# A transformer block with gathered experts: own places for the first two rows, copies one row later, and single heads split between VectorE and ScalarE

## The chip, the core and the metric

The kernel runs on one core of a Trainium2 chip. The metric is the device time of one execution in microseconds (us); lower is better. All data is float32.

## The reference

Two transformer blocks over 512 tokens of width 1024. The part around the change is the expert retrieval (PEER) at the end of the first block, and the attention of the second:

```python
def peer(h, w_query, sub_keys, u_experts, v_experts):
    def chunk(xc):                                  # 128 tokens
        qh = (xc @ w_query).reshape(128, 8, 256)    # 8 heads
        s1 = einsum('thd,hnd->thn', qh[..., :128], sub_keys[:, 0])
        s2 = einsum('thd,hnd->thn', qh[..., 128:], sub_keys[:, 1])
        v1, i1 = top_k(s1, 16); v2, i2 = top_k(s2, 16)
        cand = v1[..., :, None] + v2[..., None, :]  # 256 sums
        vs, ci = top_k(cand, 16)
        idx = i1[ci // 16] * 128 + i2[ci % 16]      # of 16384 experts
        g = softmax(vs)
        z = einsum('td,thkd->thk', xc, u_experts[idx])
        return einsum('thk,thkd->td', gelu(z) * g, v_experts[idx])
...
def second_block(x, ...):
    # projection; per-head norms of q and k; rope on the first group
    # group 0: 8 single query heads over 2 key heads
    # group 1: 4 pairs, softmax(s1) - lam * softmax(s2), with a relative bias
    # output projection, then a squared-relu MLP of width 4096
```

Ahead of it the first block has windowed and neighbourhood attention and its output projection.

## The kernel before

The program is written by engine: for each there is one list of instructions in the order of the code, and semaphores between them. Nothing reorders it. TensorE is PE in the rows, VectorE DVE, ScalarE ACT, GpSimd POOL, SyncE SP.

**The gather.** 128 tokens lie on the partitions; each has 8 x 16 = 128 experts, so there are 4 x 128 = 512 rows n. Row n is one indirect DMA of GpSimd (line 624) that fetches for each of the 128 tokens one expert's `u` and `v`, 2 x 1024 words a token, 1.05 MB in all, into `ring[n % 6]`. Then, for row n:
- VectorE multiplies `u` with the token's state and sums into `z` (`dot`, line 2138),
- ScalarE takes gelu of `z`, multiplies it with the gate, and spreads the weight over a diagonal, `diag` (`weight_row`, lines 1493 to 1502),
- TensorE multiplies `diag` with `v` and adds to the tile's sum in PSUM (`weighted_row`, line 964, two matmuls of 128x512). For the rows in `ROWS_DVE` VectorE does this instead (`add_row`, lines 2117 and 2120, two operations), into another bank, which `fold` adds to the result.

A ring place is free for row n when row n-6 has both its `z` and its product; GpSimd waits for these. The ring's first places lie on the first block's output weights, so row 0 waits for that projection too.

**What runs beside it.** In each pass of the loop over n every engine takes one step of `stream`, unless n is in `PAUSE`. The stream's first part (`choose`) finds the experts in 16 groups u of 20 steps each, group u of the tables `QUERY_AT`, `TURN_AT`, `SCORE_AT` and so on: TensorE multiplies queries (line 880, weights `w_q`, four matrices that SyncE loads, line 471), ScalarE copies, VectorE picks the largest. `LEAD` = 8 steps and one group are done ahead of row 0. The stream's second part projects tiles 0 to 2 for the second block (line 918; 40 steps a tile). `after_gather(i)` adds tile i's sum to the residual. `HEADS_AT` names the rows from which tile i's heads are squared, summed, rooted and normed (`heads_behind`: ScalarE line 1475, VectorE line 2047, a ScalarE table load to the root and one back). `PLACE_AT` names the rows at which TensorE turns a tile's keys or queries (line 667, from `rqk`), and at which ScalarE and VectorE copy what was turned (`kTb`, `qTb`; lines 1506, 1510, 2143, 2147).

**The second attention.** `UNITS2` are 48 units (i, g, h): for each tile a pair (g = 1) and two singles (g = 0, heads j and j+4), four times; in the last tile the four pairs come first. In step u the engines take: TensorE the scores of u (a pair's alone, two singles' together), the turning of unit u-2, the values of u-3 (line 1063); VectorE the maxima of u, the joining of pair u-1 (line 2228), the copy of single u-2 (`place2`, line 2234); ScalarE the exponentials of u (line 1556) and the copy of pair u-2 (line 1571). Three places `probTb` take the copies in turn.

## Time and profile before

| | us |
|---|---|
| median of 3 runs | 2253.18 |
| lowest, highest | 2252.62, 2261.78 |
| the profiled execution | 2264.02 |
| its span, first to last instruction | 2262.2 |

| engine | busy us | share of the span |
|---|---|---|
| TensorE, matmuls | 2024.7 | 90% |
| VectorE | 1361.9 | 60% |
| ScalarE | 868.7 | 38% |
| GpSimd | 896.1 | 40% |

The profile comes from one execution. Busy times overlap, and a share is a mean over parts of the program with different limits. An indirect DMA's busy time on GpSimd is that of its issue. The two records of a matmul of 128x512 in float32 count as two matmuls.

### The profile page before, as it was taken

What the parts mean: (1) busy time and instruction counts of PE and PEld (TensorE: products, weight loads), DVE (VectorE), ACT (ScalarE), POOL (GpSimd) and SP (SyncE); (2) the same over time, 40 slices, a digit from 0 to 9 for tenths busy, and PEclk for the clock granted to TensorE, in tenths of its full rate; (3) what the DMA queues carried; (4) which work ended last, traced back from release to release, by engine and by line L of the source; (5) the groups of instructions that cost most, each with busy time, mean ns of one, the idle gap of its engine ahead of it and who ended that gap; (6) DMA issues with size and microseconds to landing.
All of it is one profiled execution on the core that took longest, in us unless ns stands there. A gap on an engine that the chain in (4) does not pass through costs nothing. (4 is left out here: it accounts for less than half of the span.)

```text
span 2262.2 us, 21666 instructions
## 1 busy us (share of the span) xinstructions
PE 2024.7 (90%) x6748; PEld 1115.8 (49%) x6748; DVE 1361.9 (60%) x3090; ACT 868.7 (38%) x2265; POOL 896.1 (40%) x621
## 2 busy tenths in 40 slices
PE   7999999999888989888678799978789999999999
PEld 5787543333333333333233334333235566888887
DVE  6334457777777777787566666774446564433432
ACT  2453324444445444444233335443334332421321
POOL 0792024676555666656245654446720100000000
PEclk9999999999999999999899999999999899999999
DMA  9544249999999999999999999999962002323321
GB/s 378 178 143 154 89 173 401 421 420 415 408 414 404 421 419 404 422 406 415 418 410 404 421 416 382 423 394 398 422 265 108 1 1 87 100 94 103 96 100 56
DMA packets 120292, 655.13 MB, mean 290 GB/s; under 512 B 11096, under 2 KB 29552, under 8 KB 49392
## 3 DMA queue, kind: packets, MB, share of 16 engines
q0 software_dynamic: 73728, 536.90, 57.8%
q1 hardware_dynamic: 43504, 111.51, 13.6%
q10 hardware_dynamic: 2944, 5.33, 0.6%
q8 instruction: 53, 0.87, 0.2%
q14 instruction: 63, 0.52, 0.1%
HBM read 651.60 MB, written 2.10 MB: 289 GB/s over the span
## 5 line engine op out<-in xcount | busy, mean ns | idle before, releaser
L964 PE MATMUL bank<-ring,diag 128*128 128x512 f32 x1940 | 951.7, 619 | 191.6 <-ACT diag L1502 184.4
L624 POOL DMA_INDIRECT ring<-in_uv,idx x512 | 757.5, 1479 | 574.9 <-PE bank L964 266.5
L2138 DVE CUSTOM_DVE_ANT_0 zjunk<-ring,h 128x1024 bf16<-128x1024 f32 x512 | 627.0, 1225 | 374.8 <-DMA ring<-in_uv,idx 371.6
L964 PEld LDWEIGHTS bank<-ring,diag 128*128 128x128 f32 x1940 | 351.1, 193 | 731.5 <-ACT diag L1502 435.6
L1493 ACT ACTIVATE zg<-z 128x1 f32<-128x1 f32 x512 | 103.4, 202 | 688.6 <-DVE z L2138 688.2
L1502 ACT ACTIVATE diag<-ident,weight 128x128 f32<-128x128 f32 x485 | 194.6, 401 | 15.8
L2308 DVE TENSOR_TENSOR ml_lo<-mlp_raw,ml_hi 128x2048 fp32r<-128x2048 f32 x32 | 73.4, 2293 | 114.5 <-ACT ml_hi L1625 114.5
L567 POOL TENSOR_SCALAR stats<-stats 128x1 f32<-128x1 f32 (+2 forms) x19 | 4.7, 249 | 331.9 <-ACT slot L1583 112.7
L880 PE MATMUL bank<-w_q,h2T 128*128 128x512 f32 x256 | 128.5, 592 | 1.8 <-ACT h2T L1392 1.8
L1625 ACT ACTIVATE ml_hi<-mlp_raw 128x2048 fp32r<-128x2048 f32 x32 | 61.1, 1909 | 121.8 <-PE bank L663 107.6
L661 PE MATMUL bank<-hTm_hi,ml_hi 128*128 128x512 f32 (+2 forms) x272 | 103.7, 381 | 1.6 <-DVE hTm_lo L2303 1.6
L663 PE MATMUL bank<-hTm_hi,ml_lo 128*128 128x512 f32 (+2 forms) x272 | 103.1, 379 | 0.0
L662 PE MATMUL bank<-hTm_lo,ml_hi 128*128 128x512 f32 (+2 forms) x272 | 103.1, 379 | 0.0
L661 PE MATMUL bank<-ml_hi,u_hi 128*128 128x512 f32 x256 | 99.6, 389 | 0.0
L662 PE MATMUL bank<-ml_lo,u_hi 128*128 128x512 f32 x256 | 99.6, 389 | 0.0
L663 PE MATMUL bank<-ml_hi,u_lo 128*128 128x512 f32 x256 | 99.6, 389 | 0.0
L918 PE MATMUL bank<-w_kvb,hTb 128*128 128x512 f32 (+1 forms) x192 | 80.6, 536 | 0.0
L880 PEld LDWEIGHTS bank<-w_q,h2T 128*128 128x128 f32 x256 | 48.6, 190 | 62.8 <-issue 60.8
L1496 ACT ACTIVATE weight<-zg,gate 128x1 f32<-128x1 f32 x256 | 75.4, 294 | 8.3
L1496 ACT ACTIVATE weight<-zg,late 128x1 f32<-128x1 f32 x256 | 75.3, 294 | 8.3
L1258 ACT ACTIVATE prob<-prob,nm 128x257 f32<-128x257 f32 (+3 forms) x64 | 33.4, 522 | 98.2 <-DVE nm L1805 98.1
L918 PEld LDWEIGHTS bank<-w_kvb,hTb 128*128 128x128 f32 x192 | 37.7, 197 | 41.5 <-issue 40.8
(251 smaller groups left out, 2700.4 us busy)
## 6 DMA issues: line engine op xcount, KB each, us to landing
ada_w<-in_w_ada SPq DMA_DIRECT2D x24, 1024.0 KB
mlp_raw<-in_w_up SPq DMA_DIRECT2D x16, 1024.0 KB, 5.5
mlp_raw<-in_w_down SPq DMA_DIRECT2D x16, 1024.0 KB, 5.0
win_raw<-in_w_in SPq DMA_DIRECT2D x9, 1024.0 KB, 6.8
w_q<-in_w_query SPq DMA_DIRECT2D x8, 1024.0 KB, 9.2
ring<-in_uv,idx POOLq DMA_INDIRECT x512
w_kvb<-in_w_in SPq DMA_DIRECT2D x8, 640.0 KB
x<-in_x SPq DMA_DIRECT2D x8, 512.0 KB, 12.6
```

The costliest lines, as they stand in the source:

```text
L624: e.indirect_dma_start(ring[n % RING], None, a["uv"], bass.IndirectOffsetOnAxis(ap=idx[i][:, j:j + 1], axis=0)).then_inc(s[f"d_ring{n % RI ...
L661: e.matmul(out_ap, lhs[0], rhs[0], start=first, stop=False)
L662: e.matmul(out_ap, lhs[0], rhs[1], start=False, stop=False)
L663: return e.matmul(out_ap, lhs[1], rhs[0], start=False, stop=end)
L880: last = e.matmul(bank[4], h2T[:, k, :], w_q[u % 4][k // 4][:, k % 4, :], start=(k == 0), stop=(k == 7))
L918: t = e.matmul(bank[project_bank(c)][:, 0:hi - lo], hT2[i][:, k, :], weights2(i, g, k), start=(k == 0), stop=(k == 7))
L964: t = e.matmul(bank[2 * (i % 2) + half], diag[added_by_pe(n) % 4], ring[n % RING][:, 1024 + 512 * half:1536 + 512 * half], start=(j == 0), ...
L1493: e.activation(zg[:, j:j + 1], z[:, j:j + 1], ACT.Gelu_apprx_tanh).then_inc(s["a_z"], 1)
L1496: e.activation(weight[:, j:j + 1], zg[:, j:j + 1], ACT.Copy, scale=gate_w[i][:, j:j + 1]).then_inc(s["a_w"], 1)
L1502: e.activation(diag[d % 4], ident, ACT.Copy, scale=weight[:, j:j + 1]).then_inc(s["a_d"], 1)
L2138: e.tensor_tensor_reduce(out=zjunk, in0=ring[n % RING][:, 0:1024], in1=h2[:, i, :], scale=1.0, scalar=0.0, op0=ALU.mult, op1=ALU.add, accu ...
L2308: e.tensor_tensor(ml_lo[c % 2], mlp_raw[c % 3], ml_hi[c % 2].bitcast(F32), ALU.subtract).then_inc(s["v_ml"], 1)
```

## The change

It has six parts.

1. Rows 0 and 1 go to `first_rows`, two places at 156 and 164 KB, where the fourth query matrix `w_q[3]` is put later. They wait for the end of the first attention alone; row 2 has the old waits. SyncE loads `w_q[3]` only after rows 0 and 1 have `z` and product.
2. `DELAY` = 2: groups 1 to 15 of the chooser, and all behind them in the stream, come two steps later.
3. `PAUSE` has ten more rows, 383 to 401 by two; `ROWS_DVE` has 377, 380 and 444 in addition; tile 2 is folded at row 382, not 378, tile 3 at 470, not 453.
4. `HEADS_AT` is moved from rows 402, 418, 437 to 404, 421, 450.
5. `PLACE_AT` is moved from rows 446 to 456, two apart, to 456 to 475, three apart with seven between 465 and 472; and ScalarE and VectorE copy a turned group one row after TensorE turned it.
6. In the second attention ScalarE copies the singles with head 0 to 3 as well; VectorE keeps 4 to 7.

```diff
+BY_ACT2 = [g == 1 or h < 4 for i, g, h in UNITS2]
+PLACE2 = [sum(b == BY_ACT2[u] for b in BY_ACT2[:u]) for u in range(len(UNITS2))]
...
-PAUSE = (*range(131, 138), *range(259, 266))
-ROWS_DVE = (*range(317, 377, 3), *range(402, 440, 6))
-FOLD_AT = {378: 2, 453: 3}
+PAUSE = (*range(131, 138), *range(259, 266), *range(383, 402, 2))
+ROWS_DVE = (*range(317, 381, 3), *range(402, 450, 6))
+FOLD_AT = {382: 2, 470: 3}
...
-HEADS_AT = {402: 0, 418: 1, 437: 2}
-PLACE_AT = {446: (16, 0), 448: (0, 0), 450: (16, 1), 452: (0, 1), 454: (16, 2), 456: (0, 2)}
+HEADS_AT = {404: 0, 421: 1, 450: 2}
+PLACE_AT = {456: (16, 0), 459: (0, 0), 462: (16, 1), 465: (0, 1), 472: (16, 2), 475: (0, 2)}
...
+        first_rows = [tile(f"first_row_{n}", 156 + 8 * n, 2048) for n in range(2)]
...
+        def row(n):
+            return first_rows[n] if n < 2 else ring[n % RING]
...
             for n in range(1, 4):
+                if n == 3:
+                    q.wait_ge(s["v_z"], 2)
+                    q.wait_ge(s["p_acc"], 2)
                 for half in (0, 1):
                     load_query(n, half)
...
                 if n == 0:
+                    q.wait_ge(s["p_o"], NU)
+                if n == 2:
                     q.wait_ge(s["p_out"], 8)
                     q.wait_ge(s["v_x1"], 12)
...
-                if n in PLACE_AT:
-                    lo, i = PLACE_AT[n]
+                if n - 1 in PLACE_AT:
+                    lo, i = PLACE_AT[n - 1]
                     (place_keys if lo else place_queries)(i)
...
             def place2(u):
                 q.wait_ge(s["p_t2"], u + 1)
                 q.wait_ge(s["p_o2"], u - 2)
+                q.wait_ge(s["p_pr2"], 18)
...
-                if 0 <= u - 2 < n_u and UNITS2[u - 2][1]:
+                if 0 <= u - 2 < n_u and BY_ACT2[u - 2]:
                     place2(u - 2)
```

The order on GpSimd at the start of the gather, before and after (the two instructions ahead are the root of tile 2's norm):

```order
L569 TENSOR_TENSOR stats<-stats,neg_half 128x1
L624 DMA ring_0<-in_uv,idx_0 128x2048
L624 DMA ring_1<-in_uv,idx_0 128x2048
L624 DMA ring_2<-in_uv,idx_0 128x2048
L624 DMA ring_3<-in_uv,idx_0 128x2048
```

```order
L581 TENSOR_TENSOR stats<-stats,neg_half 128x1
L638 DMA first_row_0<-in_uv,idx_0 128x2048
L638 DMA first_row_1<-in_uv,idx_0 128x2048
L638 DMA ring_2<-in_uv,idx_0 128x2048
L638 DMA ring_3<-in_uv,idx_0 128x2048
```

Only the targets of the first two rows differ; the place in the order is the same.

The order on ScalarE at the first two turned groups, before and after (three instructions make a row's weight; `kTb` and `qTb` take what TensorE turned):

```order
L1502 ACTIVATE diag_2<-ident,weight 128x128
L1506 ACTIVATE kTb<-bank4 128x4x128
L1493 ACTIVATE zg<-z 128x1
L1496 ACTIVATE weight<-zg,late 128x1
L1502 ACTIVATE diag_3<-ident,weight 128x128
L1493 ACTIVATE zg<-z 128x1
L1496 ACTIVATE weight<-zg,late 128x1
L1502 ACTIVATE diag_0<-ident,weight 128x128
L1510 ACTIVATE qTb<-bank4 128x4x128
```

```order
L1514 ACTIVATE diag_2<-ident,weight 128x128
L1518 ACTIVATE kTb<-bank4 128x4x128
L1505 ACTIVATE zg<-z 128x1
L1508 ACTIVATE weight<-zg,late 128x1
L1514 ACTIVATE diag_3<-ident,weight 128x128
L1505 ACTIVATE zg<-z 128x1
L1508 ACTIVATE weight<-zg,late 128x1
L1514 ACTIVATE diag_0<-ident,weight 128x128
L1505 ACTIVATE zg<-z 128x1
L1508 ACTIVATE weight<-zg,late 128x1
L1514 ACTIVATE diag_1<-ident,weight 128x128
L1522 ACTIVATE qTb<-bank4 128x4x128
```

Between the two copies there are now three row weights, not two, and the groups come ten rows later. What the copy stands behind is seen on TensorE, whose order there is, before and after (`ring_1` to `ring_5` are the places of the rows, `rqk_0` holds the tile's keys and queries, banks 2 and 3 take the rows' products):

```order
L964 MATMUL bank2<-ring_1,diag_2 128x512
L964 MATMUL bank3<-ring_1,diag_2 128x512
L667 MATMUL bank4<-ident,rqk_0 128x128 x4
L667 MATMUL bank7<-ident,rqk_0 128x128
L964 MATMUL bank2<-ring_2,diag_3 128x512
L964 MATMUL bank3<-ring_2,diag_3 128x512
L964 MATMUL bank2<-ring_3,diag_0 128x512
L964 MATMUL bank3<-ring_3,diag_0 128x512
L667 MATMUL bank4<-ident,rqk_0 128x128 x4
L667 MATMUL bank7<-ident,rqk_0 128x128 x4
```

```order
L978 MATMUL bank2<-ring_5,diag_1 128x512
L978 MATMUL bank3<-ring_5,diag_1 128x512
L681 MATMUL bank4<-ident,rqk_0 128x128 x4
L681 MATMUL bank7<-ident,rqk_0 128x128
L978 MATMUL bank2<-ring_0,diag_2 128x512
L978 MATMUL bank3<-ring_0,diag_2 128x512
L978 MATMUL bank2<-ring_1,diag_3 128x512
L978 MATMUL bank3<-ring_1,diag_3 128x512
L978 MATMUL bank2<-ring_2,diag_0 128x512
L978 MATMUL bank3<-ring_2,diag_0 128x512
```

Before, TensorE turned the keys behind the product of the row with `diag_2`, and ScalarE's copy stood directly behind that same `diag_2`. Now the turn stands behind the product with `diag_1`, and the copy on ScalarE still behind `diag_2`, which is one row later.

The order on ScalarE at the start of the second attention, before and after (`probb` are exponentials, from `probb` for a pair and from a bank for a single; `probTb` is the copy of what TensorE turned, bank 5 or 6):

```order
L1556 ACTIVATE probb_0,rs<-probb_0,nm 128x512
L1556 ACTIVATE probb_1,rs<-probb_1,nm 128x512
L1556 ACTIVATE probb_2,rs<-bank2,nm 128x512
L1556 ACTIVATE probb_3,rs<-bank3,nm 128x512
L1571 ACTIVATE probTb_0<-bank5 128x512
L1556 ACTIVATE probb_4,rs<-probb_4,nm 128x512
L1556 ACTIVATE probb_5,rs<-probb_5,nm 128x512
L1556 ACTIVATE probb_0,rs<-bank2,nm 128x512
```

```order
L1568 ACTIVATE probb_0,rs<-probb_0,nm 128x512
L1568 ACTIVATE probb_1,rs<-probb_1,nm 128x512
L1568 ACTIVATE probb_2,rs<-bank2,nm 128x512
L1568 ACTIVATE probb_3,rs<-bank3,nm 128x512
L1584 ACTIVATE probTb_0<-bank5 128x512
L1568 ACTIVATE probb_4,rs<-probb_4,nm 128x512
L1568 ACTIVATE probb_5,rs<-probb_5,nm 128x512
L1584 ACTIVATE probTb_1<-bank6 128x512
L1568 ACTIVATE probb_0,rs<-bank2,nm 128x512
```

The copy of the single with head 0 now stands on ScalarE behind the exponentials of the next pair (`probb_4`, `probb_5`).

## Rows read from the trace of the kernel before

**Rows 1.** Page, the span in 40 equal slices: GB/s moved by the DMA.

```profile
GB/s 378 178 143 154 89 173 401 421 420 415 408 414 404 421 419 404 422 406 415 418 410 404 421 416 382 423 394 398 422 265 108 1 1 87 100 94 103 96 100 56
```

**Rows 2.** Stretches: window, us, busy (count) of PE, PEld, DVE, ACT, POOL; PEclk, DMA, GB/s.

```profile
345.00:365.00 20.00, 20.00 (x47) 8.84 (x46) 12.70 (x40) 7.19 (x24) 8.67 (x9) 0.99 0.95 360
...
365.00:380.00 15.00, 13.66 (x34) 5.34 (x32) 12.19 (x32) 6.55 (x21) 9.35 (x7) 1.00 1.01 425
...
1350.00:1380.00 30.00, 28.49 (x73) 12.61 (x72) 19.95 (x35) 18.16 (x45) 13.86 (x11) 1.00 0.97 380
...
1390.00:1420.00 30.00, 25.99 (x65) 12.39 (x64) 24.17 (x47) 14.69 (x41) 14.81 (x12) 0.94 0.97 385
...
1470.00:1480.00 10.00, 8.94 (x20) 3.25 (x18) 4.18 (x7) 4.27 (x12) 6.81 (x6) 1.00 0.96 366
...
1510.00:1550.00 40.00, 31.77 (x86) 13.79 (x85) 23.99 (x44) 15.41 (x49) 14.46 (x14) 0.96 0.96 364
...
1560.00:1650.00 90.00, 71.93 (x147) 24.62 (x146) 44.92 (x73) 32.33 (x108) 71.21 (x37) 1.00 1.01 422
...
1697.00:1897.00 200.00, 191.36 (x902) 115.27 (x901) 116.88 (x289) 72.95 (x168) 17.11 (x22) 0.92 0.12 44
...
1897.00:2257.00 360.00, 358.43 (x1610) 296.33 (x1609) 129.99 (x115) 100.25 (x101) 0.74 (x2) 1.00 0.27 90
```

**Rows 3.** Timeline, gather start: start, us, engine, line, operation, count [idle <- releaser].

```profile
287.24 3.10 SPq L471 DMA_DIRECT2D w_q<-in_w_query  x6
...
323.55 0.54 POOL L569 TENSOR_TENSOR stats<-stats,neg_half 128x1 f32<-128x1 f32 x1
...
327.89 1.20 POOL L624 DMA_INDIRECT ring<-in_uv,idx  x1 [3.80 <-issue]
...
337.67 1.28 ACT L1493 ACT_TABLE_LOAD   x1
...
339.99 6.40 PE L964 MATMUL bank<-ring,diag 128*128 128x512 f32 x8 [2.96 <-ACT diag L1502]
...
344.56 1.41 POOL L624 DMA_INDIRECT ring<-in_uv,idx  x1 [6.78 <-PE bank L964]
```

**Rows 4.** Timeline of TensorE beside the projection of tile 2.

```profile
1341.00 1.02 PE L918 MATMUL bank<-w_qb,hTb 128*128 128x512 f32 x2
...
1341.86 1.88 PE L964 MATMUL bank<-ring,diag 128*128 128x512 f32 x4
...
1343.58 1.02 PE L918 MATMUL bank<-w_qb,hTb 128*128 128x512 f32 x2
```

**Rows 5.** Timeline at the first head group of tile 0.

```profile
1389.60 1.40 DVE L2117 TENSOR_SCALAR bank<-ring,weight 128x512 f32<-128x512 f32 x2
...
1391.82 1.06 ACT L1475 ACTIVATE slot<-rqk 128x1024 f32<-128x1024 f32 x1 [3.94 <-DVE late L2047]
...
1393.78 3.45 PE L964 MATMUL bank<-ring,diag 128*128 128x512 f32 x4 [2.48 <-ACT diag L1502]
```

**Rows 6.** Timeline at a turned group of queries.

```profile
1507.23 1.04 PE L667 MATMUL bank<-ident,rqk 128*128 128x128 f32 x8
...
1507.87 0.60 ACT L1510 ACTIVATE qTb<-bank 128x512 f32<-128x512 f32 x1 [2.51 <-PE bank L667]
...
1509.37 1.98 PE L964 MATMUL bank<-ring,diag 128*128 128x512 f32 x4 [1.10 <-ACT diag L1502]
```

**Rows 7.** Timeline of the second attention; last line, TensorE's waits: us, count, longest.

```profile
1714.93 0.59 ACT L1571 ACTIVATE probTb<-bank 128x512 f32<-128x512 f32 x1
...
1718.20 0.69 DVE L2234 COPY probTb<-bank 128x512 f32<-128x512 f32 x1
...
1718.94 0.18 ACT L1556 ACTIVATION_READ_ACCUMULATOR probb<-probb,nm 128x1 f32 x1
...
1720.39 1.00 PE L1063 MATMUL bank<-vb,probTb 128*128 128x64 f32 x8
...
PE bank L667 <- DVE probb L2228: 6.5, 8, 2.3
```

## Prediction of the time after

> **What bounds the kernel now.** I read the page first, its bandwidth line over 40 slices [rows 1]. The reader is to see that from slice 7 to slice 29 the DMA moves 382 to 423 GB/s almost without a dip, while on either side it does not. So the span has three parts with different limits: a start of some 325 us, the gather of 512 expert rows from 328 us into the 30th slice, and a tail of 600 us. Next, the table of stretches [rows 2]. From 1560 to 1650 us, where nothing but rows and their products runs, the rate is 422 GB/s; a row is 1.05 MB, so 2.48 us. The gather is paid in bytes: time is lost where the rate falls under 422, because a place of the ring came free too late, or where other bytes are moved in between. The same table gives the tail: TensorE 191.36 us busy of the 200 from 1697 to 1897 us, at a mean clock of 0.92, and after that 358.43 of 360 at full clock, which this change doesn't touch.
>
> So I price the change in DMA time during the gather, and in TensorE's waits during the second attention. The loss of a stretch is its length times (1 - rate/422).
>
> **Part 1, places of their own for rows 0 and 1.** Before, row 0 is issued at 327.89 us, when the projection's last matmuls have freed the ring's first place. GpSimd ends its root (323.55 + 0.54) at 324.1, so now rows 0 and 1 go out from about 324.4, some 3.5 us earlier [rows 3]. Who gains by that? Row 6 is the first to reuse a ring place, and its wait is on row 0's product as before, although row 0 no longer stands there. That product (339.99 us) follows ScalarE's table load at 337.67, which stands behind the query group 1 on ScalarE, and that behind TensorE's projection; nothing of that chain is moved. Row 6 is issued at 344.56 in both kernels. I take a gain of 0.
>
> What is paid: the fourth query matrix (two of the six loads in the SyncE row [rows 3], 1024 KB each) used to land before row 0, with the DMA idle afterwards. Its place is now held by rows 0 and 1, and the load waits for their second product, so it runs at about 347 us, inside the gather. 2.10 MB at 425 GB/s (365 to 380 us [rows 2]) are 4.9 us. From 345 to 365 us the rate was 360 GB/s, so 20 us x (1 - 360/425) = 3.1 us of it fall into gaps. Net +1.9 us; the bounds are 0 (all of it in gaps) and +4.9 (none). Behind that wait on SyncE stand only the loads of the second block's weights, which wait for query 15 some 700 us later.
>
> The Trainium skill's page "DMA: Bandwidth & Descriptors", section "Issuing engines are not separate DMA queues", says that loads issued by different engines interleave on the same 16 DMA engines, and that issuing from several saves only issue time. Read strictly, that speaks against this edit: the load would cost its full 4.9 us and the total below would come to 2247; the 360 GB/s row says that part of it finds room.
>
> **Part 2, the chooser two steps later.** The same work in other rows. The need is not close: group u is ready about row 20u + 2 and wanted from row 32u. VectorE no longer stands behind score group 1 before its second dot product, which helps nobody, since ScalarE is behind the same group. I take 0; a collision made or avoided costs about as much as the one from 1390 to 1420 us, 2.6 us (below), so +/-2.6.
>
> **Part 3, ten pauses between rows 383 and 401, and 30 rows on VectorE in place of 27.** On TensorE a projection step takes 0.86 us (1341.00 to 1341.86) and a row 1.72 (1341.86 to 1343.58), together 2.58 against 2.48 for the DMA [rows 4]: here TensorE is the bound. From 1350 to 1380 us it is busy 28.49 of 30 and the rate is 380 GB/s [rows 2]: 30 x (1 - 380/422) = 3.0 us lost. With every second step paused the mean is 2.15 us a row, and the loss should mostly go. The ten steps come back in rows 436 to 447, at 2.58 a row: 10 x 0.1 = 1.0 us at most. The three rows that VectorE takes over free 3 x 1.72 = 5.2 us of TensorE and cost VectorE two operations each, 1.40 us a row by the pair at 1389.60 [rows 5], 4.2 us in all, hidden behind the DMA (if that cover is gone, 4.2). I take -2.0 us, bounds -3.0 and 0.
>
> **Part 4, the head groups at rows 404, 421 and 450.** Before, group 0's first sum fell behind VectorE's added row: pair at 1389.60, sum behind it, ScalarE idle 3.94 us, TensorE 2.48 us [rows 5], and when it came back it was at half clock (four records 3.45 us, against 1.88 in [rows 4]). The stretches lose 30 x (1 - 385/422) = 2.6 us and 10 x (1 - 366/422) = 1.3 us [rows 2]. In the new tables groups 0 and 2 no longer meet an added row, but the two table loads and ScalarE's wait for the first sum remain. I take -2.3 of the 3.9; bounds 0 and -3.9.
>
> **Part 5, turned groups copied a row later.** This is the clearest wait in the trace [rows 6]. TensorE turns a group at 1507.23, right behind a row's product; ScalarE, which stands at the copy, idled 2.51 us for it, and the next row's weight stands behind the copy, so TensorE then idles 1.10 us. There are six such groups, two rows apart. From 1510 to 1550 us the rate is 364 GB/s: 40 x (1 - 364/422) = 5.5 us. Copied a row later, the turn has been done for most of a row when ScalarE arrives, and only the copies (0.60 us) are left; they are three rows or more apart. I take -4.5; bounds -1 and -5.5. What is late next is again the DMA.
>
> **Part 6, ScalarE copies singles 0 to 3.** 16 copies leave VectorE (0.69 us) for ScalarE (0.59) [rows 7]. The moved copy is the one at 1718.20, ended 1718.89; VectorE then waits for TensorE anyway, so the path doesn't notice. On ScalarE it now stands behind both exponentials of the next pair, the second ending with its read at 1719.12: done at 1719.7 and so 0.8 us later. The values that need it start at 1720.39: 0.7 us to spare. Only where VectorE is loaded with the output work does the copy matter: TensorE waits 6.5 us in all for the combined pair, 8 times [rows 7]. Three such places at 0.7 us give -2. Bounds: -8 (the 6.5 and one fall of the clock) and +4.
>
> **Sum.** +1.9 + 0 - 2.0 - 2.3 - 4.5 - 2.0 = -8.9 us. The profiled execution took 2264.0 us with a span of 2262.2; it would be 2255.1. It is the slowest of what is shown; against the median of the runs, 2253.2, I forecast 2244.3.
>
> **Rivals.**
> (a) Slower than before. If the values that need the moved copy start earlier than in [rows 7], each copy is exposed: 16 x 0.8 = 13 us in place of -2, total 2244.3 + 15 = 2259. It decides where a single's values start less than 0.8 us after the old copy's end; the row shows 1.5. Against it too: ScalarE is busy only 72.95 of 200 us [rows 2]. Chance 0.1.
> (b) The debt comes back. The ten steps that were moved push heads and turned groups together in rows 436 to 475, and parts 3 to 5 bring 2 us rather than 8.8: 2251. For it: VectorE is at 24.17 of 30 in such a stretch. Chance 0.2.
> (c) The second attention gains 8 us, because shorter waits keep the clock up: the mean of 0.92 over 200 us is 16 us of missing clock. 2238. Chance 0.15.
> (d) The early rows do start the stream 3.5 us earlier, and the query load is hidden: 2244.3 - 3.5 - 1.9 = 2239. The issue of row 6 speaks against it. Chance 0.08.
> The forecast has the rest, 0.47.
>
> **Numbers.** Predicted 2244 us. The range takes in (b), (c), (d) and the bounds of the forecast's terms, and leaves out most of (a): 2235 to 2257. A measurement of this kernel tells about 0.5% from no change, 11.3 us: faster is below 2241.9, which is (c), (d) and about a quarter of the forecast: 0.34. Slower, above 2264.4, needs (a) with lost clock on top: 0.06. The rest, 0.60.
>
> **What would show it.** Part 1: rows 0 and 1 issued near 324.4, row 6 near 344.6, the matrix landing after 347, and the rate from 345 to 365 us near 420. Parts 3 to 5: the stretch of rows 384 to 480 shorter by 7 to 9 us, no idle time on ScalarE before the turned copies. Part 6: VectorE's wait before its first maximum longer by 0.7 us, and no wait of TensorE for the ScalarE copy. Row 6 issued at 341, or values waiting for ScalarE, would make me wrong.

## The result and the profile after

| | before | after |
|---|---|---|
| median of 20 executions each, us | 2261.38 | 2251.45 |
| lowest, highest | 2251.73, 2265.98 | 2248.41, 2262.68 |
| ratio of the two | | 0.9968 (0.9956 to 0.9979) |
| the profiled execution, its span | 2264.02, 2262.2 | 2252.75, 2250.6 |

The kernel is faster by 0.32%, some 7 us. Two more comparisons, in other jobs, gave 0.9979 (0.9961 to 0.9997) and 0.9973 (0.9951 to 0.9994).

One thing in the times has to be seen first. The executions of one kernel fall into two groups with a gap between them. Of the 20 of before, 6 lie from 2251.7 to 2255.7 and 14 from 2260.5 up. The three runs that I was shown had two of the lower group in them, so their median of 2253.2 stood for the smaller group, and the profile (2264.0) came from the larger. Below, "the upper group" is the executions above 2256.5 us.

The page after, its bandwidth line (40 slices as in [rows 1]):

```profile
GB/s 377 179 147 147 97 148 391 421 417 414 415 412 413 421 416 404 418 420 403 418 418 411 421 417 399 403 414 415 416 301 109 1 1 94 94 95 109 94 96 57
```

The slices that held 382 and 394 before hold 399 and 414; the one between them fell from 423 to 403, and the gather's first full one from 401 to 391. The stretches of [rows 2], same columns, after:

```profile
345.00:365.00 20.00, 17.23 (x40) 7.27 (x39) 8.43 (x26) 4.64 (x16) 7.92 (x8) 1.00 0.95 384
...
1350.00:1380.00 30.00, 27.08 (x64) 11.61 (x63) 19.79 (x34) 17.05 (x42) 13.99 (x12) 0.94 0.97 378
1390.00:1420.00 30.00, 26.13 (x60) 11.31 (x61) 24.34 (x46) 14.90 (x40) 16.01 (x12) 1.00 1.01 412
1470.00:1480.00 10.00, 8.84 (x22) 3.80 (x21) 4.96 (x9) 3.59 (x12) 5.44 (x6) 1.00 0.97 365
1510.00:1550.00 40.00, 33.48 (x90) 14.54 (x89) 29.09 (x57) 20.31 (x56) 24.04 (x17) 0.96 1.01 416
1697.00:1897.00 200.00, 191.43 (x936) 116.95 (x935) 110.91 (x272) 81.68 (x186) 17.88 (x24) 0.97 0.13 45
```

Five things are to be read here. The turned groups' stretch went from 364 to 416 GB/s and the head group's from 385 to 412: there parts 4 and 5 did what they were to do. The stretch from 1350 to 1380 us didn't move (380, now 378), although TensorE is busy 1.4 us less: part 3 did nothing there. The stretch from 1470 to 1480 us, which the prediction put down to the head group of tile 2, has 365 where it had 366. The start went up only from 360 to 384. And in the second attention TensorE is as busy as before (191.4 of 200), while its mean clock rose from 0.92 to 0.97, and the span ends 8 us nearer to the gather's end (597.8 us behind the last row's issue, before 605.7).

What stands ahead of the stretch from 1470 to 1480 us on GpSimd, before (with ScalarE's first wait for the head group) and after:

```profile
1469.64 0.94 POOL L624 DMA_INDIRECT ring<-in_uv,idx  x1 [4.27 <-DVE z L2138]
...
1481.58 1.06 ACT L1475 ACTIVATE slot<-rqk 128x1024 f32<-128x1024 f32 x1 [3.90 <-DVE late L2047]
```

```profile
1469.25 1.01 POOL L638 DMA_INDIRECT ring<-in_uv,idx  x1 [4.26 <-issue]
```

In both kernels a row is issued 4.3 us late ahead of this stretch. Before, the head group's wait of 3.90 us comes only at its end, at 1481.6 us.

The start of the gather, after; the answer to [rows 3]:

```profile
323.27 0.54 POOL L581 TENSOR_TENSOR stats<-stats,neg_half 128x1 f32<-128x1 f32 x1
324.13 2.07 POOL L638 DMA_INDIRECT first_row<-in_uv,idx  x1 [0.32 <-issue]
...
339.71 6.34 PE L978 MATMUL bank<-first_row,diag 128*128 128x512 f32 x8 [2.96 <-ACT diag L1514]
344.28 1.02 POOL L638 DMA_INDIRECT ring<-in_uv,idx  x1 [6.77 <-PE bank L978]
346.12 0.80 SPq L480 DMA_DIRECT2D w_q<-in_w_query  x2
```

Row 0 goes out at 324.1 and row 6 at 344.3, as in before (344.6); the query matrix is issued at 346.1, inside the gather.

ScalarE's waits ahead of the six copies (us in all, times, longest), before from 1490 to 1560 us, and after from 1490 to 1590 us, since its last two copies stand at 1570 and 1576 us:

```profile
ACT qTb L1510 <- PE bank L667: 8.5, 3, 3.1
ACT kTb L1506 <- PE bank L667: 7.5, 3, 2.5
```

```profile
ACT kTb L1518 <- PE bank L681: 3.5, 3, 2.6
ACT qTb L1522 <- PE bank L681: 1.4, 1, 1.4
```

The waits ahead of the six copies, 16.0 us in all, are down to 4.9. The first four copies wait 0.8 us together; the last two, those of tile 2, wait 2.65 and 1.40 us. The prediction had named idle time ahead of a turned copy as something that would make it wrong, and of this there is a rest (2.0 us in all in each of the two repeats of the changed kernel).

TensorE's waits in the second attention, 1697 to 1897 us, before (the other one is the last of [rows 7]) and after:

```profile
PE bank L1032 <- ACT probb L1556: 2.1, 2, 1.2
```

```profile
PE bank L681 <- DVE probb L2244: 6.7, 8, 2.7
PE bank L1046 <- ACT probb L1568: 1.2, 1, 1.2
PE bank L1075 <- ACT probTb L1584: 0.6, 1, 0.6
```

The wait for the joined pair, from which I took 2 us, is 6.7 us where it was 6.5. Of the two waits for ScalarE's exponentials, 2.1 us together, one is left, of 1.2 us; and there is a new one of 0.6 us for a copy by ScalarE.

### The profile page after: what moved, and what is told of

It is laid out like the page before. It is cut to its first block and busy times, and to the rows that moved or that the text cites. A ratio compares the mean times of both kernels' runs of the same rounds, so it can differ in the third digit from the quotient of the medians.

```text
span 2250.6 us, 21649 instructions
## 1 busy us (share of the span) xinstructions
PE 2013.1 (89%) x6736; PEld 1110.5 (49%) x6736; DVE 1356.7 (60%) x3080; ACT 876.2 (39%) x2278; POOL 908.4 (40%) x621
## 5 line engine op out<-in xcount | busy, mean ns | idle before, releaser
L978 PE MATMUL bank<-ring,diag 128*128 128x512 f32 x1920 | 938.4, 617 | 188.4 <-ACT diag L1514 187.3
L638 POOL DMA_INDIRECT ring<-in_uv,idx x510 | 766.7, 1503 | 555.8 <-PE bank L978 246.3
L978 PEld LDWEIGHTS bank<-ring,diag 128*128 128x128 f32 x1920 | 345.7, 192 | 718.2 <-ACT diag L1514 441.5
```

Source lines behind the costliest of these rows:

```text
L638: e.indirect_dma_start(row(n), None, a["uv"], bass.IndirectOffsetOnAxis(ap=idx[i][:, j:j + 1], axis=0)).then_inc(s[f"d_ring{n % RING}"], 16)
L978: t = e.matmul(bank[2 * (i % 2) + half], diag[added_by_pe(n) % 4], row(n)[:, 1024 + 512 * half:1536 + 512 * half], start=(j == 0), stop=(j ...
```

## The experiments

Each run is one edit of before or after; a few are the same kernel again. Its times were taken beside runs of the kernel before, and its trace was read at the same four points. The table has for each the rows' issue times on GpSimd (line 638 or its like) as differences, and the tail, from the last row's issue to the end of the span. All in us.

| kernel | part 1 | parts 3, 4 and new places | copy a row later | part 6 | rows 6 to 32 | 32 to 384 | 384 to 511 | tail |
|---|---|---|---|---|---|---|---|---|
| before | | | | | 65.9 | 917.5 | 328.5 | 605.7 |
| before_a | | | | | 66.5 | 914.2 | 327.9 | 606.1 |
| before_b | | | | | 66.0 | 915.7 | 328.2 | 597.4 |
| only_singles | | | | x | 66.0 | 915.1 | 330.9 | 609.7 |
| only_first_rows | x | | | | 69.9 | 916.2 | 330.0 | 597.7 |
| only_late_copy | | | x | | 66.8 | 915.4 | 324.8 | 596.9 |
| only_tables | | x | | | 66.4 | 915.2 | 323.1 | 609.3 |
| no_late_copy | x | x | | x | 69.8 | 916.0 | 325.5 | 609.6 |
| no_singles | x | x | x | | 69.2 | 916.4 | 321.3 | 596.5 |
| no_singles_again | x | x | x | | 69.3 | 914.3 | 323.4 | 609.9 |
| no_first_rows | | x | x | x | 65.3 | 914.3 | 320.4 | 597.7 |
| after | x | x | x | x | 69.5 | 914.1 | 324.9 | 597.8 |
| after_again | x | x | x | x | 69.6 | 914.8 | 320.7 | 596.4 |
| after_third | x | x | x | x | 69.8 | 914.5 | 320.8 | 609.8 |
| singles_last_tile | x | x | x | last tile | 69.5 | 915.0 | 321.7 | 608.7 |
| singles_first_tiles | x | x | x | tiles 0 to 2 | 70.1 | 914.6 | 320.5 | 598.5 |
| no_pauses | x | all but the pauses | x | x | 69.4 | 914.4 | 320.6 | 597.0 |
| early_6_7 | x | x | x | x | 76.4 | 915.1 | 319.6 | 597.6 |
| early_no_singles | x | x | x | | 76.9 | 914.6 | 319.7 | 597.6 |
| early_no_pauses | x | all but the pauses | x | x | 77.4 | 912.2 | 321.2 | 597.5 |

Part 2 is in all but the three of before and the four named "only_". In the last three kernels row 6 itself is sent 10 us sooner, which makes their first stretch longer. Rows 32 to 384 take 915.6 us on the mean of the seven without part 2 and 914.8 on that of the first eight named "no_" or "after" with it (they spread over 3.3 and 2.3 us): part 2 can't be told from nothing.

**The parts alone.** First rows:

```diff
-            return ring[n % RING]
+            return first_rows[n] if n < 2 else ring[n % RING]
```

(with the waits of part 1; nothing else of the change)

> The kernel before with part 1 alone (places of their own for rows 0 and 1, the fourth query matrix loaded behind them). My step says +1.9 us, by the load inside the gather: row 6 issued at 344.5 and row 32 some 3.3 us later than in before, as in the changed kernel, and the 3 us still there at row 511. Rival: the debt is made good at the loads of the second block's weights (rows 272 to 320), so that row 511 is issued at 1656.5 +/- 1 and the whole is 0 +/- 1 us.

Measured: rows 6 to 32 take 69.9 us instead of 65.9 to 66.5, and nothing of it comes back by row 511; 1.0011 (0.9993 to 1.003) of before. The rival is out, and my +1.9 was about half of the cost.

Late copy:

```diff
-                if n in PLACE_AT:
-                    lo, i = PLACE_AT[n]
+                if n - 1 in PLACE_AT:
+                    lo, i = PLACE_AT[n - 1]
```

(on ScalarE and VectorE; the old `PLACE_AT`)

> The kernel before with only the second half of part 5: turned groups are still turned at rows 446 to 456, two apart, but copied one row later. My prediction puts -4.5 us on part 5. If the copy behind the turn was the cost: rows 448 to 464 are issued 4 us sooner than before (44.3 us there), DMA over the stretch above 400 GB/s, -3 to -5 us in all. If the cost was that the groups stand two rows apart and not where the copy stands: less than 1 us of it.

Measured: rows 384 to 511 in 324.8 against 328.2 in the mean of before's three traces, and against 329.1 with the two others of the old tables: 3.4 to 4.3 us less. 0.9993 (0.9974 to 1.0013). The DMA over the old stretch:

```profile
1510.00:1550.00 40.00, 33.33 (x84) 14.28 (x85) 23.77 (x39) 16.01 (x51) 18.92 (x16) 0.96 1.00 403
```

403 GB/s in place of 364 (364 to 384 in the five traces with the old tables and the old copy). ScalarE's waits ahead of the six copies, which are 16.0 us in each of those five, are 3.0:

```profile
ACT qTb L1517 <- PE bank L676: 3.0, 1, 3.0
```

The place of the copy made the waits. What they cost is less than the 3.4 to 4.3 us. Row 448 is issued at 1492.9 us, ahead of the first copy at 1500.0, and 2.0 of the 4.3 us lie in rows 384 to 448, which the copies can't touch. Rows 448 to 511 take 159.0 us against 161.4 on the mean of the five; but one of these five, before_a, has 158.6.

The tables without the late copy, from after and from before:

> The changed kernel with turned groups copied in the row in which they are turned, but still three rows and more apart. Theory A, the copy right behind the turn is what cost: from row 448 to row 480 4 to 5 us come back, row 511 near 1657. Theory B, groups two rows apart were the cost, and three apart are enough: row 511 within 1 us of the changed kernel's 1652.8.

> The kernel before with the new tables of parts 3, 4 and 5 (pauses, rows on VectorE, folds, head groups, places), the copies in the old row. I forecast -2.0 for part 3 and -2.3 for part 4, so 4.3 us less over rows 384 to 448, 166.9 us there before. The trace of the changed kernel shows 166.8 us there, which says 0: then row 448 is issued within 1 us of before, and the whole is the same as before within 0.1%.

Measured: no_late_copy 325.5 and 0.9996 (0.9972 to 1.0019), only_tables 323.1 and 0.998 (0.9962 to 0.9998); their mean is 4.8 less than the old tables' 329.1. Rows 448 to 511, where the turned groups act, take 160.1 and 159.5 us in these two, and 156.5 to 158.1, mean 157.2, in the ten kernels that have the tables and the late copy: copying later is worth 2.7 us there, less than either the 4 to 5 of theory A or my 4.5. Theory B is out, for three rows between the groups leave the waits as they were. The waits of no_late_copy:

```profile
ACT qTb L1522 <- PE bank L681: 8.7, 3, 3.3
ACT kTb L1518 <- PE bank L681: 7.8, 3, 2.8
```

That is 16.5 us, and in only_tables they are 18.2. What the tables save lies mostly ahead of any turned group: rows 384 to 448 take 164.5 us in these two against 167.7 with the old tables. Row 448 of only_tables was issued at 1491.3, 3.6 us before that of before, where I had expected no change from the trace of after.

The pauses:

```diff
-PAUSE = (*range(131, 138), *range(259, 266), *range(383, 402, 2))
+PAUSE = (*range(131, 138), *range(259, 266))
```

> The changed kernel without the ten pauses of part 3 (its VectorE rows and folds stay). My step gave the pauses and the rows together -2.0 us, for TensorE is the bound from 1350 to 1380 us. In the trace of the changed kernel the rate there is as low as before (378 GB/s), and behind ScalarE's table loads for tile 2's norm TensorE idles 1.86 us. If those loads are what holds the stretch, the pauses bring nothing: row 448 and row 511 are issued within 1.5 us of the changed kernel's (from row 32 on). If the step is right, row 416 comes 2 to 3 us later.

> early_6_7 (rows 6 and 7 sent early) without the ten pauses. early_6_7 took 11.3 us less than before from row 32 to row 511; the changed kernel 7.0 and 10.5 in two traces, no_pauses 11.1. If the pauses cost something, this one takes 13 us less or more; if they are worth nothing, 10 to 12.5; if they bring the 2 us of my step, under 10. The whole: 0.994 to 0.996 of before.

Measured: rows 384 to 511 in 320.6 without them, 324.9, 320.7 and 320.8 with them in the three traces of the changed kernel; on early_6_7 (below) 321.2 without and 319.6 with. 0.9991 (0.9966 to 1.0015) and 0.9979 (0.9951 to 1.0006). From row 32 to row 511, early_no_pauses takes 12.6 us less than before: just outside the band for "nothing" by that count, but only because rows 32 to 384, ahead of every pause, took 912.2. In the gather the pauses are worth nothing that these traces can tell (for the share of long executions see the table further down). ScalarE and TensorE in the trace of after suggest why:

```profile
1357.21 1.28 ACT L1476 ACT_TABLE_LOAD   x1
1358.50 0.29 ACT L1476 ACTIVATE stats<-stats,eps 128x1 f32<-128x1 f32 x1
1358.82 1.28 ACT L1505 ACT_TABLE_LOAD   x1
...
1361.13 2.75 PE L978 MATMUL bank<-ring,diag 128*128 128x512 f32 x4 [1.86 <-ACT diag L1514]
1363.66 1.92 PE L932 MATMUL bank<-w_qb,hTb 128*128 128x512 f32 x2
```

The norm of tile 2 takes ScalarE to the root's table and back, 1.28 us each. The row's weight is late by that, TensorE now stands idle for 1.86 us, and the projection step after it takes 1.92 us in place of 1.02, at half clock. The clock is not the same in every trace. After_again has the same wait, and the step behind it takes 1.02 us:

```profile
1365.83 1.98 PE L978 MATMUL bank<-ring,diag 128*128 128x512 f32 x4 [1.86 <-ACT diag L1514]
1367.65 1.02 PE L932 MATMUL bank<-w_qb,hTb 128*128 128x512 f32 x2
```

The trace of after has such falls of the clock at 1361 and at 1436 us (0.83 over the ten microseconds from 1357.9, 0.61 from 1436 to 1442); its two repeats have 1.00 at the same rows, and their rows 384 to 511 take 4 us less. The same two loads are in before. There TensorE was so far behind (28.49 of 30 us busy [rows 2]) that it waited 0.18 us. I took TensorE out of the way, and what came next was ScalarE. That these loads hold the rate is read from the rows; no run moved them. The Trainium skill's page "ScalarE: Activation LUTs", section "What ACT_TABLE_LOAD costs", has 1283 ns for a load, as here, and a further drain of 1380 ns; the rows show 0.01 us from the end of the first load to the next activation, so here the measured 1.28 decides.

**Part 6 and the two groups.**

```diff
-BY_ACT2 = [g == 1 or h < 4 for i, g, h in UNITS2]
+BY_ACT2 = [g == 1 for i, g, h in UNITS2]
```

(with the counts that the last copies are waited for with)

> The kernel before with part 6 alone (ScalarE copies the singles 0 to 3 of the second attention). Theory A, that the gain of the change comes from the gather: -2 us of the kernel before, the gather's last row issued where before issues it, the tail (last row's issue to the end, 605.7 us in the trace of before) at 604. Theory B, that it comes from TensorE's clock in the second attention, which in the trace of after is 0.97 against 0.92 over 200 us: -5 to -8 us, with a tail near 598 and a clock of 0.95 or more from the end of the gather to the output projection.

> The changed kernel with part 6 undone. Theory A: the gather's gain stays (last row issued near 1652.8, as in the changed kernel), so -5 to -7 us of the kernel before. Theory B: the tail goes back to 604 to 606 us and the clock there to 0.92, so -1 to -4 us of the kernel before.

Measured: only_singles 0.9987 (0.9969 to 1.0006), no_singles 1.0 (0.9982 to 1.0018). The tails contradict both theories taken plainly: 609.7 with part 6, 596.5 without. So the trace of one execution can't decide it; the falls of the clock in the tail have to be compared. In every trace it falls at about 16, 84 and 132 us after the last row's issue. In those with a tail of 597 none follows until the last few us; in those of 606 to 610 it falls again, at 146 and 201 us, and mostly at 260. Two executions of the changed kernel, which issue their last row at 1652.8 and 1652.6, show it. After (the second attention's last tile, its end, the MLP):

```profile
1782.80:1789.80 7.00, 5.21 (x23) 3.34 (x23) 4.38 (x12) 3.08 (x7) 0.74 (x2) 0.69 0.01 2
1796.80:1803.80 7.00, 5.77 (x26) 2.96 (x24) 4.62 (x12) 3.43 (x9) 2.23 (x3) 1.00 0.00 0
1852.80:1860.80 8.00, 8.00 (x48) 5.40 (x48) 3.48 (x7) 3.94 (x10) 1.24 (x3) 1.00 0.00 0
1909.80:1918.80 9.00, 9.00 (x42) 7.49 (x42) 5.41 (x6) 4.27 (x5) 0.00 (x0) 1.00 0.45 134
```

The same stretches of after_third:

```profile
1782.80:1789.80 7.00, 5.22 (x28) 3.89 (x28) 5.14 (x14) 3.08 (x7) 0.74 (x2) 0.78 0.01 2
1796.80:1803.80 7.00, 5.77 (x22) 3.19 (x21) 5.05 (x12) 2.66 (x7) 1.30 (x3) 0.75 0.00 0
1852.80:1860.80 8.00, 8.00 (x35) 6.13 (x35) 3.62 (x8) 3.34 (x8) 3.50 (x4) 0.64 0.00 0
1909.80:1918.80 9.00, 7.43 (x42) 7.39 (x42) 4.96 (x5) 3.75 (x5) 0.00 (x0) 0.68 0.34 100
```

The granted clock (third from the end) is 1.00 in the last three of the one and 0.75, 0.64 and 0.68 in the other, on the same code. Ahead of the fall at 132 us TensorE idles 1.79 us for the joined pair, and ahead of that at 146 us 1.23 us for ScalarE, in both. The difference of the two tails is 12.0 us, of the size of the distance between the groups. The clock accounts for it, as far as two digits tell. The two tails as a whole:

```profile
1652.80:2250.60 597.80, 578.63 (x2605) 424.64 (x2604) 258.89 (x431) 192.84 (x312) 21.34 (x29) 0.98 0.25 84
```

```profile
1652.60:2262.40 609.80, 589.62 (x2605) 433.25 (x2604) 258.46 (x431) 192.88 (x312) 21.31 (x29) 0.96 0.24 82
```

The missing clock is 597.8 x 0.02 = 12 us in the one and 609.8 x 0.04 = 24 us in the other.

The traces part earlier than at 146 us. Ten microseconds around the first fall, before_b (tail 597.4) and before_a (606.1):

```profile
1672.20:1682.20 10.00, 7.45 (x19) 3.86 (x20) 7.17 (x15) 1.19 (x2) 1.49 (x4) 0.83 0.99 374
```

```profile
1669.60:1679.60 10.00, 7.90 (x18) 4.06 (x19) 6.75 (x14) 1.19 (x2) 1.50 (x4) 0.66 0.99 392
```

The first fall lasts twice as long in the second. It is long, with 0.66 over such ten, in all eight traces with a long tail, and in two of the twelve with a short one: after and singles_first_tiles, which both have ScalarE's copies in tiles 0 to 2. Without these copies five of five long first falls were followed by a long tail, with them three of five.

Then only the share of the upper group can tell kernels apart, and it takes many executions:

> The changed kernel once more, beside the next two. In its first 20 executions 4 lay at 2257 us or more, 16 below; of the kernel before, 14 of 20 lay above 2260. The traces show why there are two groups: three falls of TensorE's clock in the tail are in all of them, and in some two or three more follow from 146 us after the last row's issue (tail 606 to 610 us instead of 597). Theory B (part 6 makes these further falls rarer): at most a third of the executions are in the upper group, and the mean is 4 us or more below that of no_singles_again. Theory C (the share in the upper group is chance, or belongs to the chip): the two means differ by 2 us or less.

> The changed kernel with part 6 undone, once more and on the same chip as after_again. Before, 8 of 12 executions were in the upper group. Theory B: more than half are again, mean 4 us or more above after_again. Theory C: as many as in after_again, means within 2 us.

> early_6_7 with part 6 undone. early_6_7 had none of 8 executions in the upper group (2244.1 to 2249.4). Theory B: without part 6 half of them fall into it, mean 2251 or more. Theory C: mean within 2 us of 2246.7. The gather is as in early_6_7, the last row's issue near 1645.

> The changed kernel, third time, as the reference of the two. 5 of its 32 executions so far lay above 2256, their mean is 2252.6. Again at most a third above 2256 if that share belongs to the kernel; about 60% if it was luck.

> The changed kernel in which ScalarE copies singles 0 to 3 only in the last tile, VectorE the others. If the last tile's copies are what makes the further falls of the clock (from 146 us after the last row) rarer, at most a third of the executions are in the upper group (above 2256) and the mean is within 2 us of after_third. If the earlier tiles' copies do it, more than half are there, and the mean is near that of the kernels without part 6, 2256 to 2257.

> The changed kernel in which ScalarE copies singles 0 to 3 in tiles 0 to 2 only. The opposite: if the last tile's copies do it, half or more of the executions lie above 2256; if the earlier tiles' do, at most a third.

| kernel | part 6 | in the upper group |
|---|---|---|
| before, five jobs | no | 94 of 152 |
| no_singles, no_singles_again | no | 15 of 24 |
| after, after_again, after_third | yes | 8 of 44 |
| singles_last_tile | last tile | 10 of 12 |
| singles_first_tiles | tiles 0 to 2 | 4 of 12 |
| only_first_rows, only_late_copy, only_tables | no | 25 of 36 |
| early_no_singles | no | 2 of 12, 4 by its own gap |
| only_singles, no_late_copy | yes | 9 of 24 |
| no_pauses, early_no_pauses | yes | 10 of 24 |
| no_first_rows, early_6_7 | yes | 0 of 16 |

The pair on one chip stands at 1 of 12 (after_again, mean 2252.2, 0.9979) against 7 of 12 (no_singles_again, mean 2256.1, 0.9986): 3.9 us, where theory B wanted 4. after_third has 3 of 12. singles_last_tile is at 1.0004 (0.9982 to 1.0026), singles_first_tiles at 0.9969 (0.9949 to 0.999). So part 6 works by making the further falls rarer, 18% in the changed kernel and 62% in before; over all kernels that have it whole 27 of 108, and 136 of 224 over those without. As far as 12 executions each can tell, it is the copies in tiles 0 to 2 that do it, ahead of the fall at 132 us, not those in the last tile, although the 0.8 us wait that vanished lies there. How they do it stays open: TensorE's waits of over 0.5 us from the first fall to 146 us are the same to 0.1 us in both, but for the one at 84 us, which is 2.7 with part 6 and 2.2 or 2.3 without, and one at 19 us, which is 0.9 to 1.4 whatever the kernel. Nor is part 6 all that moves the share. No_pauses has it whole and ran beside after_again, yet 5 of its 12 are in the upper group, and its mean of 2256.3 is as high as that of no_singles_again. Whether the pauses, some 280 us ahead of the tail, do something to the share or this is chance, 12 executions don't tell.

**Rows 6 and 7 sent early.** Row 6 waits for the product of row 0, which no longer lies in its place:

```diff
-                if n == RING:
+                if n == RING + 2:
                     root_x(3)
                 if n >= RING:
                     q.wait_ge(s["v_z"], n - RING + 1)
-                    if n - RING in ROWS_DVE:
+                    if n < RING + 2:
+                        pass
+                    elif n - RING in ROWS_DVE:
```

> The changed kernel in which rows 6 and 7 no longer wait for the products of rows 0 and 1 (which lie in places of their own), only for their dot products; GpSimd's root of tile 3 moves behind row 7. Theory A: part 1 gained nothing because row 6 still waited; rows 6 and 7 then go out at 333 and 336 instead of 344.3 and 346.8, fill the gap in the DMA, and row 32 is issued 4 to 5 us sooner than in the changed kernel. Theory B: from row 8 on TensorE's products (busy 17.2 of 20 us from 345 to 365) hold the ring anyway, and row 32 comes less than 1.5 us sooner.

> The changed kernel with part 1 undone. In only_first_rows the part cost the gather 4.5 us. If the parts add up, the last row is issued at about 1652.8 - 4.5 = 1648 us (8 us sooner than before), and the kernel is faster than the changed one by 0.2%: 0.994 to 0.995 of before. If the debt of part 1 hides a limit that comes later, row 511 stays near 1652.

Measured, early_6_7: 2247.2 us, 0.9949 (0.9927 to 0.9971) of before. Its start:

```profile
333.34 0.94 POOL L640 DMA_INDIRECT ring<-in_uv,idx  x1 [0.31 <-issue]
335.91 0.93 POOL L640 DMA_INDIRECT ring<-in_uv,idx  x1 [1.64 <-DVE z L2156]
...
347.73 1.22 POOL L640 DMA_INDIRECT ring<-in_uv,idx  x1 [9.97 <-PE bank L980]
```

and the stretch of the gap, which had 360 before and 384 after:

```profile
345.00:365.00 20.00, 19.57 (x46) 8.46 (x45) 10.73 (x32) 6.04 (x20) 10.19 (x8) 1.00 1.01 421
```

Rows 6 and 7 leave at 333.3 and 335.9, and row 32 comes 85.4 us after row 0, in after 89.6: 4.2 us won. The theory that TensorE's products hold the ring anyway is out. Undoing part 1 instead gives 2248.4 us, 0.9951 (0.9931 to 0.997), with rows 6 to 32 back at 65.3. Both beat before, and can't be told from each other. The changed kernel did not run beside them, and its interval overlaps with theirs; but their last rows are issued at 1644.6 and 1647.4 us, its own at 1652.6 to 1653.2 in three traces. early_no_singles has 0.9964 (0.9945 to 0.9984) and a mean of 2251.5, with four of its 12 executions above a gap from 2252.4 to 2256.1; early_6_7 has a mean of 2246.7 and none of 8 above 2249.4. Early_no_pauses, with part 6, has 5 of 12 above 2260 and a mean of 2253.2, so these small numbers are not to be pressed.

**The baseline.**

> The kernel before, unchanged, for another trace. If its first trace was a usual one: row 6 to row 511 in 1312 us (1311.9 and 1312.0 in before and only_singles), within 1 us, and a tail of either 597 or 606 to 610. If the gather's own time varies by several us from execution to execution, 1308 to 1310.

> The same once more: row 6 to row 511 in 1312 us within 1 us if the first trace was usual, 1308 to 1310 if not; tail 597 or 606 to 610.

Measured: 2261.5 and 2255.4 us; rows 6 to 511 take 1308.6 and 1309.9 us. The trace that I predicted from, 1311.9, was 2 to 3 us longer than these, nearly all of it in rows 32 to 384. The tails are one of each kind.

## Why the prediction was right or wrong

The difference forecast was 8.9 us; measured were 7 us in the first comparison, 5 and 6 in the two later. I gave 0.60 to a difference within 0.5%, and it is within; 0.32% is nevertheless clear of the interval, so that the bound I set for what can be told from no change was too coarse for 20 executions a side. That the differences are close is in part luck: part 1 and the waits of part 6 came out worse than forecast, and what made up for them is a change in how often the clock falls, which my sum doesn't contain. The steps, by the means of the table:

- **The base.** The largest error, and a step that failed: "It is the slowest of what is shown" took the profile, 2264.0, and the median of three, 2253.2, for one kernel and its scatter. They are the two groups. The median of three lay 8.2 us below that of twenty, 2261.4, so that 2244.3 stood 17 us under the kernel it was to be compared with. By the profile's own count, 2255.1, the result is 2252.75; by the median, 2244.3, it is 2251.45. What the kernel can be said to take is a mean over the groups.
- **Part 1, +1.9.** Measured +3.5 (69.6 on the mean of the ten with it in the order of the changed kernel, 66.1 without). The mechanism held: row 6 did not move (344.3 for 344.6 us; over all traces in this order 344.2 to 348.1 with part 1 and 344.6 to 349.0 without), and the load fell into the gather. Its size was off: I let 3.1 of 4.9 us go into gaps. The rate of that stretch rose only by 24 GB/s over 20 us (384 for 360), which is 0.48 of the 2.10 MB. By the Trainium skill's page "DMA: Bandwidth & Descriptors", section "Issuing engines are not separate DMA queues", loads from different engines share the same 16 DMA engines, and read strictly that gives the full 4.9 us; the measured 3.5 lies between. Rival (d) fell as the row of 344.28 said. That row 6 waited for a place which was already free the step names in passing ("although row 0 no longer stands there") and doesn't price: it was worth 4 us, as early_6_7 shows.
- **Part 2, 0.** Measured -0.8, within the spread.
- **Part 3, -2.0.** The step that failed: "with every second step paused [...] the loss should mostly go". It didn't. The rate there is 378 GB/s for 380, and without the pauses the gather is as fast. By the rows a second limit lay right under the first, ScalarE's table loads for tile 2's norm, and I had not asked what is late next there.
- **Parts 4 and 5, -2.3 and -4.5.** The sum of 3 to 5 was -8.8; rows 384 to 511 measured 321.3 on the mean of the ten kernels with all of them, against 329.1, so -7.8. Of this 3.6 lie in rows 384 to 448 (167.7, now 164.1), ahead of every turned group, where parts 3 and 4 act: no run parts the head groups from the rows on VectorE. The other 4.2 lie in rows 448 to 511 (161.4, now 157.2), and 2.7 of them are the late copy. The mechanism of part 5 held, and the wait was the clearest row of the trace; but the copy brought 2.7 us of the 4.5. In part 4 the 1.3 us of the stretch from 1470 to 1480 us can't be the head group's: with that group moved thirteen rows on they are still lost. Rival (b) would have left 2 and is out.
- **Part 6, -2.0.** The step that failed: "Three such places at 0.7 us give -2". The wait for the joined pair didn't shrink (6.5, now 6.7), and the short tails are 597.2 without part 6 and 597.5 with it. By itself the part is worth nothing. What it does is near rival (c), to which I gave 0.15 and 8 us, but by another way than the shorter waits that (c) names: it lets TensorE's clock fall less often. (62% - 18%) of some 10 us is 4.4 us on the mean. I had seen the mean clock of 0.92 and taken it as a fixed loss. Rival (a), the exposed copies, came to one wait of 0.6 us.

The sum by the traces is +3.5 - 0.8 - 7.8 + 0.3 = -4.8 us and by the groups another -4.4, together 9.2, where the means of all executions differ by 6.1 (2259.1 over 152, 2253.1 over 44). 3 us of this stay open. They are not in the shares: the lower group's mean is 2252.8 us in before and 2251.1 in the changed kernel, the upper group's 2263.1 and 2261.9. So inside the groups the change is worth 1.1 to 1.7 us, where the traces say 4.8, and about three quarters of what it brings on the mean comes from the share. One part may be that the upper group itself is higher in the edited kernels: both long tails of before are 606, the six of others 609 or 610, with a third further fall; two traces are few to say so. For the lower group, 3 us short as well, no trace shows why.

## What to carry to other kernels

Look at the times of all executions before the median: where they form two groups, the share of each is something a change can move, and one trace shows one of the two. Where a pause or a move takes the bound off one engine, look in the same rows for the wait that lay hidden behind it, since it sets the end now. And when a buffer gets a place of its own, go through the waits of all that used to share the place: here the new place alone made the gather 3.5 us longer, and the gain of 4.2 us came when the two waits that had become needless were taken out.

## What the runs showed that I had not expected

- The same code on the same chip took 2249 to 2254 us eleven times and 2265.7 once (after_again). Of the twenty traces, eight have a fall of TensorE's clock at 146 us after the last row's issue, and all eight have one near 201 as well; none has the later without the earlier.
- A fall of the clock has consequences of its own. In before, before_a and before_b, with the same waits of TensorE from 1697 us on (6.5, 6.5 and 6.3 us for the joined pair, 2.1 for ScalarE), the tail was 605.7, 606.1 and 597.4 us.
- As far as 12 executions each tell, copies that ScalarE makes in tiles 0 to 2 change how often the clock falls in the tile that follows, without any wait of TensorE that becomes shorter (6.7 or 7.0 us for the joined pair with them, 6.3 to 6.5 without; for the exponentials 2.1 us in singles_first_tiles as in before).
